# Hybrid decoder layer on one core: front projection in fp32 replaced by split fp32r operands in three products, taken column group by column group

### What does this kernel compute?

```python
u = rms_norm(h, norm_mix_w)                       # h: 16 meta rows and 512 rows of x, 1024 wide
a_q, a_ckv, i_q, i_k, i_w, b_qkv, b_z, b_beta, b_a = jnp.split(u @ w_in, points, axis=-1)   # 3408 columns
q = apply_rope(rms_norm(a_q.reshape(B, T, A_HEADS, A_HEAD_DIM), q_norm_w), cos_a, sin_a)
k, v = jnp.split(rms_norm(a_ckv, kv_norm_w) @ w_kv_up, 2, axis=-1)
k = apply_rope(rms_norm(k.reshape(B, T, A_HEADS, A_HEAD_DIM), k_norm_w), cos_a, sin_a)
q_idx = apply_rope(i_q.reshape(B, T, IDX_HEADS, IDX_DIM), cos_i, sin_i)
k_idx = apply_rope(i_k[:, :, None, :], cos_i, sin_i)[:, :, 0]
o_a = sparse_index_attention(q, k, v, q_idx, k_idx, w_idx).reshape(B, T, A_WIDTH)
o_b = gated_deltanet(b_qkv, b_z, b_beta, b_a, conv_w, a_log, dt_bias, delta_norm_w)
h = h + jnp.concatenate([o_a, o_b], axis=-1) @ w_out
return h + moe_ffn(rms_norm(h, norm_ffn_w), w_router, b_router, w_gate_up, b_gate_up, w_down, b_down)
```

### What does the change do?

Every weight group of the projection (512 columns, or 336) is split in SBUF: ScalarE writes a rounded fp32r copy (`round_in`), VectorE the remainder over the raw weights (`low_in`), in 26 pieces of 128x1024 (the last two 128x1344). The normalized rows are split in the same way at the transposes, so that each product becomes three: high by high, low by high, high by low. The gain `norm_mix_w` moves from the copy out of PSUM into the row scaling ahead of the transposes, all five of which now come first. The second part no longer goes tile by tile but in 18 units of one column group and one token tile; squares with accumulation, square roots with scale and bias and the copies out of the transposes are on ScalarE, `pre` and `rp` have two or three copies, and the rotation is cut into 16 jobs of at most 8 heads, whose transposes are issued behind the products of later units. Loads are reordered: only the identity comes ahead of the weights, two groups are loaded while the units run, and x is loaded a second time for the residual after the last unit.

```diff
--- before.py
+++ after.py
@@ -176,7 +176,18 @@
...
+        RAW_SLOT, HI_SLOT = (0, 1, 2, 3, 0, 3, 0), (4, 5, 4, 5, 4, 5, 4)
...
+        def in_piece(n):
+            g = min(n // 4, 6)
+            size = 1024 if g < 6 else KD * NPROJ // 2
+            return g, slice(size * (n - 4 * g), size * (n - 4 * g) + size)
...
+        UNITS = [(3, t) for t in range(5)] + [(4, t) for t in range(1, 5)] + [(5, t) for t in range(1, 5)] + [(6, t) for t in range(5)]
...
+                sp.dma_start(x_rows[t], x[0, P * t:P * t + P, :]).then_inc(x_in[t + 1], 16)
+            sp.dma_start(kc[:, K_ID:K_ID + P], konst[:, K_ID:K_ID + P]).then_inc(ident_in, 16)
+            for s in range(2):
+                sp.dma_start(w_group(s), w_in0[:, :, C_BQKV + 512 * s:C_BQKV + 512 * s + 512]).then_inc(slot_in[s], 16)
+            sp.dma_start(kc[:, K_UI:], konst[:, K_UI:]).then_inc(konst_in, 16)
+            sp.dma_start(w_group(2), w_in0[:, :, C_BQKV + 1024:C_BQKV + 1536]).then_inc(slot_in[2], 16)
+            sp.dma_start(w_group(3), w_in0[:, :, 512:1024]).then_inc(slot_in[3], 16)
+            sp.wait_ge(conv_ps, 8)
+            sp.dma_start(w_group(0), w_in0[:, :, C_Z:C_Z + 512]).then_inc(slot_in[0], 16)
+            sp.wait_ge(conv_ps, 16)
+            sp.dma_start(wkv, w_kv_up[0].rearrange("(k p) n -> p k n", p=P)).then_inc(slot_in[1], 16)
+            sp.wait_ge(proj_ps, 5)
+            sp.dma_start(w_group(3), w_in0[:, :, 0:512]).then_inc(slot_in[3], 16)
+            sp.wait_ge(proj_ps, 9)
+            sp.dma_start(gC[:, :, 0:328], w_in0[:, :, 1024:1352]).then_inc(slot_in[0], 16)
...
+            def round_in(n):
+                g, cols = in_piece(n)
+                s = RAW_SLOT[g]
+                act_e.wait_ge(slot_in[s], (16, 16, 16, 16, 32, 32, 64)[g])
+                if g == 1:
+                    act_e.wait_ge(d_u, 5)
+                elif g in (2, 3, 4):
+                    act_e.wait_ge(conv_ps, 8 * (g - 1))
+                elif g > 4:
+                    act_e.wait_ge(proj_ps, (5, 9)[g - 5])
+                A(slot_r[HI_SLOT[g]][:, cols], slot(s)[:, cols], ACT.Copy).then_inc(in_hi, 1)
...
+            for n in range(4):
+                round_in(n)
+            for t in range(5):
+                at, n = tok_cols[t]
+                for half in range(2):
+                    act_e.wait_ge(u_T, 2 * t + half + 1)
+                    A(u_hi[:, 4 * half:4 * half + 4, at:at + n],
+                      ps[(2 * t + half) % 8][:, :].rearrange("p (k c) -> p k c", k=4)[:, :, 0:n], ACT.Copy).then_inc(u_hi_ready, 1)
...
+                for n in SPLIT_AT.get(m, ()):
+                    round_in(n)
...
+            def low_in(n):
+                g, cols = in_piece(n)
+                s = RAW_SLOT[g]
+                dve.wait_ge(in_hi, n + 1)
+                V.tensor_tensor(slot_r[s][:, cols], slot(s)[:, cols], f32(slot_r[HI_SLOT[g]][:, cols]), ALU.subtract).then_inc(in_lo, 1)
...
+                own(V.scalar_tensor_tensor(out=utmp[t][0:n, :], in0=src, scalar=rsA[0:n, t:t + 1], in1=ffnw[0:n, :], op0=ALU.mult,
+                                           op1=ALU.mult), d_u, wait=False)
+            dve.wait_ge(d_u, 5)
+            for n in range(4):
+                low_in(n)
...
+                    dve.wait_ge(u_hi_ready, 2 * t + half + 1)
...
+                    own(V.tensor_tensor(u_lo_front_k[:, 4 * half:4 * half + ks, at:at + n], four[:, 0:ks, 0:n],
+                                        f32(u_hi[:, 4 * half:4 * half + ks, at:at + n]), ALU.subtract), u_evac, wait=False)
...
+            dve.wait_ge(colw_T, 1)
...
+            low_in(16)
+            latent(0)
+            low_in(17)
+            latent(1)
+            low_in(18)
+            low_in(19)
+            latent(2)
+            keys(0)
+            latent(3)
+            keys(1)
...
+            pe.wait_ge(u_evac, 15)
             for m in range(12):
-                s = m // 4
-                pe.wait_ge(slot_in[s], 16)
+                g = m // 4
+                w_h, w_l = in_hi_lo(g)
+                cols = slice(P * (m % 4), P * (m % 4) + P)
+                pe.wait_ge(in_lo, 4 * g + 4)
...
                 for half in range(2):
+                    o, at = ps[4 + 2 * (m % 2) + half][:, 0:264], 264 * half
                     for k in range(KD):
-                        i = M(ps[4 + 2 * (m % 2) + half][:, 0:264], w_group(s)[:, k, P * (m % 4):P * (m % 4) + P],
-                              uT[:, k, 264 * half:264 * half + 264], start=(k == 0), stop=(k == KD - 1))
+                        M(o, w_h[:, k, cols], u_hi[:, k, at:at + 264], start=(k == 0), stop=False)
+                        M(o, w_l[:, k, cols], u_hi[:, k, at:at + 264], start=False, stop=False)
+                        i = M(o, w_h[:, k, cols], u_lo(k, at, 264), start=False, stop=(k == KD - 1))
                     i.then_inc(conv_ps, 1)
-                if m % 4 == 3:
-                    pe.wait_ge(conv_ps, 2 * m + 2)
-                    pe.sem_inc(group_used, 1)
...
-            def project(t):
...
-                for b, (w, c0, c1) in enumerate(((w_group(3), 0, 512), (w_group(4), 0, 512), (gC, 0, NPROJ), (w_group(0), 0, 512))):
...
-                    for k in range(KD):
-                        i = M(ps[b][0:n, c0:c1], uT[:, k, at:at + n], w[:, k, c0:c1], start=(k == 0), stop=(k == KD - 1))
...
+            def project(u):
+                g, t = UNITS[u]
+                if u == 3:
+                    pe.wait_ge(d_ssqc, 1)
+                if u >= 4:
+                    freed_by, was = UNITS[u - 4]
+                    if freed_by == 3:
+                        pe.wait_ge(d_ckv, was + 1)
+                    elif freed_by == 4:
+                        pe.wait_ge(a_z, was)
+                    elif freed_by == 5:
+                        pe.wait_ge(d_q, was)
+                    else:
+                        pe.wait_ge(a_c6, was + 1)
+                pe.wait_ge(in_lo, (16, 20, 24, 26)[g - 3])
+                w_h, w_l = in_hi_lo(g)
+                at = tok_cols[t][0]
+                c0, c1 = (0, 512 if g < 6 else NPROJ)
+                if t == 0:
+                    c0, c1 = (0, 256) if g == 3 else (320, NPROJ)
+                o = ps[u % 4][:, c0:c1]
+                for k in range(KD):
+                    M(o, u_hi[:, k, at:at + P], w_h[:, k, c0:c1], start=(k == 0), stop=False)
+                    M(o, u_hi[:, k, at:at + P], w_l[:, k, c0:c1], start=False, stop=False)
+                    i = M(o, u_lo(k, at, P), w_h[:, k, c0:c1], start=False, stop=(k == KD - 1))
+                i.then_inc(proj_ps, 1)
...
+                pe.wait_ge(a_ckvT, 2 * t + 2)
+                if t:
+                    pe.wait_ge(kv_free, t)
+                else:
+                    pe.wait_ge(slot_in[1], 32)
                 for b in range(2):
                     for k in range(2):
                         i = M(ps[5 + b][0:n, :], ckvT[k][:, 0:n], wkv[:, k, 512 * b:512 * b + 512], start=(k == 0), stop=(k == 1))
-                    i.then_inc(kv_ps, 1)
-                if t < NT:
-                    project(t + 1)
-                pe.wait_ge(d_rope, t + 1)
-                pe.wait_ge(a_proj, 2 * t + 2)
...
+            project(0)
+            project(1)
+            turn_latent(0)
+            project(2)
+            project_kv(0)
+            turn_latent(1)
+            project(3)
+            project_kv(1)
+            turn_latent(2)
+            turn(0)
...
+            project_kv(2)
+            turn_latent(3)
...
+                project(13 + t)
+                turn(10 + t)
+            turn(15)
...
```

More of the change, by code:

```diff
@@ L195, in hybrid_layer, with in_hi_lo @@
         zs = slot(2, 2048).rearrange("p (t d) -> p t d", t=NT)
[L196 to L199, removed]
+        x_rows = [slot(5, D, D * t) for t in range(NT)]
+        pre = [slot(2, 512, 2048 + 576 * b).rearrange("p (a d) -> p a d", a=8) for b in range(2)]
+        preA = [slot(2, 256, 3200 + 256 * b).rearrange("p (a d) -> p a d", a=4) for b in range(3)]
+        rp = [slot(1, 640, 2048 + 640 * b).rearrange("p (a d) -> p a d", a=10) for b in range(3)]
+        ckv = h[:, 7 * T:7 * T + 256]
+        RAW_SLOT, HI_SLOT = (0, 1, 2, 3, 0, 3, 0), (4, 5, 4, 5, 4, 5, 4)
+        slot_r = [place(f"slot_r{s}", 4096 * s, 4096, F32R) for s in range(6)]
+        PIECES = 26
+        def in_piece(n):
+            g = min(n // 4, 6)
+            size = 1024 if g < 6 else KD * NPROJ // 2
+            return g, slice(size * (n - 4 * g), size * (n - 4 * g) + size)
+        def in_hi_lo(g):
+            n = 512 if g < 6 else NPROJ
+            return [slot_r[x[g]][:, 0:KD * n].rearrange("p (k n) -> p k n", k=KD) for x in (HI_SLOT, RAW_SLOT)]
+        UNITS = [(3, t) for t in range(5)] + [(4, t) for t in range(1, 5)] + [(5, t) for t in range(1, 5)] + [(6, t) for t in range(5)]
+        ROPES = [("k", t) for t in range(5)] + [("a", t) for t in range(2, 5)] + [("q", t) for t in range(1, 5)] + [("c", t) for t in range(1, 5)]
         square_out = r2[:, 5120:6144]
@@ L410, in _ @@
```

(303 more changed lines are left out.)

177 lines of the change are left out of this document (62 added, 115 removed).

### What does the profiler show before the change?

The page is one execution under the profiler, slowest core; times in us unless marked ns, Lnnn a source line. Parts: engine busy times, 40 slices in busy tenths (PEclk is TensorE's granted clock), DMA queues, the critical chain, the costliest instruction groups (busy, mean ns, idle before and its releaser), DMA issues.

```text
span 2054.7 us, 26878 instructions
## 1 busy us (share of the span) xinstructions
PE 1878.8 (91%) x7947; PEld 1381.5 (67%) x7947; DVE 1419.4 (69%) x1984; ACT 1060.7 (52%) x1428; POOL 235.9 (11%) x288
## 2 busy tenths in 40 slices
PE   5998775667799989999999999999999999999996
PEld 4854332667667456777777777777777777777774
DVE  3332444566783246888888888888888888888886
ACT  2211113111332124777777767777777677677774
POOL 0000000113000001121111111211211112112111
PEclk9999885788755886999999999999999999999998
DMA  9100002000000516999999999999999999999998
GB/s 312 62 1 0 0 0 82 1 1 21 1 0 1 179 41 188 359 337 377 373 347 376 356 364 376 342 376 374 341 377 361 356 376 346 370 375 344 378 368 315
DMA packets 140555, 490.78 MB, mean 239 GB/s; under 512 B 16850, under 2 KB 17956, under 8 KB 140292
## 3 DMA queue, kind: packets, MB, share of 16 engines
q1 hardware_dynamic: 128608, 447.08, 57.5%
q0 software_dynamic: 11776, 43.15, 8.0%
q10 hardware_dynamic: 132, 0.03, 0.0%
HBM read 466.62 MB, written 26.74 MB: 240 GB/s over the span
## 4 chain that ended last, share of the span: by engine, by line
PE 52%; DMA 20%; DVE 14%; SPq 4%; issue 4%; ACT 4%; DVEq 0%; POOL 0%; ACTq 0%; POOLq 0%
DMA ring<-in_w_down 18%; PE psum L1657 6%; PE psum L1659 5%; PE psum L1658 5%; PE psum L1353 5%; PE psum L1322 4%; DVE w_lo L1238 4%; SPq L435 4%; PE psum L1645 3%; PE psum L1567 3%; ACT w_hi L710 2%; PE psum L1369 2%; PE psum L1536 2%; DMA ring<-in_w_gate_up 1%; PE psum L1631 1%
## 5 line engine op out<-in xcount | busy, mean ns | idle before, releaser
L1238 DVE TENSOR_TENSOR w_lo<-ring,w_hi 128x1024 fp32r<-128x1024 f32 x698 | 823.3, 1221 | 194.7 <-ACT w_hi L710 190.9
L710 ACT ACTIVATE w_hi<-ring 128x1024 fp32r<-128x1024 f32 x698 | 715.9, 1055 | 154.4 <-DMA ring<-in_w_gate_up 70.8
L1657 PE MATMUL psum<-w_hi,xe_hi 128*128 128x512 f32 x924 | 390.8, 423 | 0.0
L1659 PE MATMUL psum<-w_hi,xe_lo 128*128 128x512 f32 x924 | 361.3, 391 | 0.0
L1658 PE MATMUL psum<-w_lo,xe_hi 128*128 128x512 f32 x924 | 360.3, 390 | 0.0
L1658 PEld LDWEIGHTS psum<-w_lo,xe_hi 128*128 128x128 f32 x924 | 173.9, 188 | 49.5 <-issue 16.1
L1657 PEld LDWEIGHTS psum<-w_hi,xe_hi 128*128 128x128 f32 x924 | 173.8, 188 | 49.3 <-issue 14.8
L1657 PE MATMUL psum<-w_hi,actT_hi 128*128 128x512 f32 x462 | 201.9, 437 | 0.3
L1659 PEld LDWEIGHTS psum<-w_hi,xe_lo 128*128 128x128 f32 x924 | 173.4, 188 | 37.7
L1658 PE MATMUL psum<-w_lo,actT_hi 128*128 128x512 f32 x462 | 182.9, 396 | 0.0
L1659 PE MATMUL psum<-w_hi,actT_lo 128*128 128x512 f32 x462 | 182.1, 394 | 0.0
(11 more groups left out here) (353 smaller groups left out, 2377.9 us busy)
## 6 DMA issues: line engine op xcount, KB each, us to landing
ring<-in_w_gate_up SPq DMA_DIRECT2D x540, 512.0 KB, 9.8
ring<-in_w_down SPq DMA_DIRECT2D x264, 512.0 KB, 10.2
ring<-in_w_in SPq DMA_DIRECT2D x6, 2048.0 KB, 20.8
ring<-in_w_out SPq DMA_DIRECT2D x2, 2048.0 KB, 10.7
acc<-h POOLq DMA_DIRECT2D x8, 512.0 KB, 5.1
h<-in_x SPq DMA_DIRECT2D x4, 512.0 KB, 7.7
xs<-r POOLq DMA_DIRECT2D x4, 512.0 KB, 2.9
out<-acc SPq DMA_DIRECT2D x4, 512.0 KB, 5.7
```

The costliest lines, as they stand in the source:

```text
L710: A(w_hi[s % RING][:, :], raw_piece(n), ACT.Copy).then_inc(w_hi_ready, 1)
L1238: V.tensor_tensor(w_lo[s % RING][:, :], raw_piece(split_piece_number(s)), f32(w_hi[s % RING][:, :]), ALU.subtract)\
L1657: M(o, hi[:, kk], wh[:, c], start=False, stop=False)
L1659: ins = M(o, lo[:, kk], wh[:, c], start=False, stop=(k == 7))
```

### How fast was the old version?

| what | value |
|---|---|
| median of the timed runs | 2056.35 us |
| the profiled execution's own time, and its span | 2056.45 us, 2054.7 us |
| TensorE busy, whole span | 1878.8 us (91%) |
| VectorE busy, whole span | 1419.4 us (69%) |
| ScalarE busy, whole span | 1060.7 us (52%) |
| first product of the projection starts | 29.33 us |
| first product of the second part (five token tiles) starts | 125.75 us |
| first product of the indexer starts | 317.31 us |
| VectorE, the convolution's multiply-add, 128x528 (L828) | 769 ns each |
| VectorE, copy of `u` out of PSUM, 128x512 (L819) | 690 ns each |

### Faster or slower?

The edit saved 3.9% of the run time.

The change takes 1974.07 us (median of 4 runs, 1971.71 to 1978.31) against 2055.76 us for the kernel before on the same chip: ratio 0.9605, 95% interval 0.9588 to 0.9623. The profiled execution has a span of 1971.3 us against 2054.7 us, 83.4 us less.

The account below looks back on a forecast made before the run. Products bind the front's first part, products and then a serial VectorE and ScalarE chain its second; 8 - 15 - 68 - 6 = -81 us gives 1975 us, range 1953 to 2000.

Parts of the forecast that it names:

- the start: Before the projection's first product: four splits on VectorE, 4.9 us, and five dearer row scalings delay it by some 8 us.
- the indexer: After the front the indexer may start at a higher clock, worth about 6 us.
- strongest rival: fp32r products at half clock throughout: the two parts take 72 and 88 us more, kernel some 2135 us; slower given 0.03.
- The first part: Convolution's 12 blocks, bound by products: 48 a block at about 0.125 us, with sums of squares about 81 us, 15 less.
- The second part: Five token tiles: 112 us of products and transposes, rotations behind products, 123 us in all instead of 191.6, 68 less.
- stalls and tail: In the second part: a tail of 5 us and some 6 us of stalls on top of 112 us.
- The latent products: In the second part, once the clock is full: about 3.3 us instead of 6.5, five times.
- the ten splits: In the second part: ten splits of 1.2 us each fit VectorE's idle time.
- The rest: After the front, the experts' loop keeps its pace; no term for it in the sum.

### Why was the prediction right?

The prediction said 1975 us and the kernel takes 1974.07; the fit to 1 us is in part luck: the start came out 3 us shorter than forecast, the indexer gave nothing of the 6 us expected, and 5 us that no step had forecast turned up in the rest of the trace. Its strongest rival, split products at half clock throughout and 2135 us, did not come: the granted clock was 0.97 and 0.96 in the two parts of the projection.

**The main cause.** The five token tiles of the projection took 191.6 us in the kernel before, and TensorE was idle for 44.8 of them because it waited for a serial chain on VectorE and ScalarE: 24.4 us for the normalized latents, 10.8 us for rotated heads, 6.8 us for the transposed latents. The change issues that chain's transposes behind products of later units. The stretch takes 122.5 us, TensorE is idle for 6.6 of them instead of 44.8, and its clock rose from 0.85 to 0.96. With the new order and fp32 products (the splits still made, their low parts unused) the kernel took 2006.86 us, 50.6 less than the kernel before on the chip of these runs (2057.45 us); with three fp32r products in the old order (rounded weights, no low parts made) it took 2021.94 us, 35.5 less, and there the three waits stood at 24.2, 10.8 and 6.8 us. With the new units and split products but 13 of the 16 rotation chains waited for before the next unit, it took 2096.01 us, more than before. The overlap is the larger half of the gain and the cheaper products the smaller one.

**The first part (12 blocks of the convolution), forecast at 81 us, 15 less: right, 82.6 us, 13.8 less.** A block of 48 products of 264 columns takes 5.98 us. The prediction had 6.0, from 0.125 us a product; the 0.234 us of a 512-column product would give 0.121 us in proportion to the columns, and it gave no working for the rest, which the measured 0.1246 us bears out. The clock explains the 1.6 us that are missing: TensorE had little to do between 25 and 35 us, its clock fell to 0.50, and the first products took 0.22 us each until about 39.5 us, some 24 of them, 2.3 us in all. The windows (us, PE busy, clock, DMA share, GB/s) show it:

```profile
25.00:30.00 5.00, 1.71 (x9) 0.93 1.02 406
30.00:35.00 5.00, 2.10 (x10) 0.50 1.05 387
35.00:40.00 5.00, 5.00 (x27) 0.55 0.78 286
40.00:45.00 5.00, 5.00 (x44) 1.00 0.01 3
```

An fp32 block takes 7.23 us for 16 products, 0.452 us each, 3.6 times one fp32r product (0.1246 us). The Trainium skill says, in "FP8 and Floating Point Precision", section "TensorE Precision Notes", that true FP32 takes four passes through the array; the trace comes near it with 3.6. Three fp32r products cost 0.374 us against 0.452 us, 17% less.

**The second part (the five token tiles, now 18 units), forecast at 123 us, 68 less: right, 122.5 us, 69.1 less.** The forecast had 112 us of work on TensorE and 11 us of stalls and tail. Measured are 115.9 us busy and 6.6 us idle, so the sum fits better than its terms. Some 2 us of the busy time are eleven products at 0.43 instead of 0.234 us, at half clock, after TensorE had waited for a chain and been busy for only 2.27 us between 190 and 195 us. The latent products took 17.3 us (forecast 16.5), and from the last projection product at 234 us to the indexer it is about 5 us, as forecast; nearly 4 us of the idle time lie in this tail. TensorE never waited for one of the ten splits there, as said. What the forecast did not separate is that of the 54 us that the new order takes off this stretch with fp32 products, 38 are idle time and 15 are the same fp32 instructions at a higher clock. The Trainium skill's "TensorE: Matmul & The Clock Gate", section "Loop structure matters more than you think", says that VectorE's copies out of PSUM do no harm to the clock as long as the next products follow at once; the trace agrees, at 0.96 with VectorE busy for 72.4 of 122.5 us.

**The start, forecast 8 us longer: right in kind, too large, 4.9 us.** From the first row scaling to the first product it went from 9.4 to 16.1 us. The chain after (start us, us, what) has the scalings, four splits and the remainders of the rows one after the other on VectorE:

```profile
18.10 3.57 DVE r L1001 x3
21.70 2.47 DVE r L1001 x2
24.19 4.63 DVE slot_r L993 x4
29.15 1.06 DVE u_lo_front L1012 x2
```

The chain before has the constants and then the first scaling:

```profile
3.49 15.38 DMA kc<-in_konst
...
19.91 0.75 DVE r L810
```

The forecast missed the left end: the first scaling no longer waits for the constants to land (18.9 us before), since only the identity is loaded ahead, so it starts at 18.10 instead of 19.91 us. That is 1.8 of the 3.1 us; the other 1.3 us are that the stretch from there on grew by 6.7 us and not by 8.

**The indexer, forecast 6 us shorter for a higher clock: wrong, no change.** It takes 29.60 us in both traces, at a clock of 0.50 both times. Its window before and after:

```profile
317.30:346.90 29.60, 23.83 (x48) 10.06 (x48) 16.38 (x33) 10.69 (x25) 0.00 (x0) 0.50 0.35 130
239.30:268.90 29.60, 23.82 (x48) 10.06 (x48) 16.37 (x33) 10.70 (x25) 0.00 (x0) 0.50 0.51 193
```

After the last unit TensorE waits for the last chain and is busy for only 1.61 of the 5 us from 235 on, at a mean clock of 0.75, and from 240 us on it is at 0.50. The indexer itself has gaps for ScalarE, and the clock did not come back in it.

**The rest, forecast unchanged: 5.4 us less in the trace.** From the indexer's first product to the end it is 1737.4 us before and 1732.0 after. TensorE has 7048 instructions there in every trace. With the old order and split products it took 1739.5 us, with the new order and fp32 products 1737.2, with the new order and one of the three products left out 1735.9, and with the chains waited for 1735.5 us. Part of the difference lies in the output projection: of its four tiles, two took 16.13 and 15.95 us before and two 14.00, and after only one took 15.98 us and three 14.00. The two kernels in the old order lie a little above the four in the new one, with one profile each, so the cause of the 5.4 us stays open. It stood in for the indexer's missing 6 us.

### What carries over to other kernels?

Where TensorE waits for a short serial chain on other engines once per tile, price the overlap by its idle time in that stage plus what the fallen clock costs on its busy time there; here 38 and 15 us, measured with fp32 products in both orders, more than the 30 us that the cheaper products give in the new order. Finer units and more buffers by themselves lose if nearly every chain is still waited for (2096 us): the gain comes with an order on all three engines in which the next products are issued first. Whether it could be had with fewer buffers was not tested. Three fp32r products in place of one fp32 product save 17% of product time when the splits fit beside them; where four of the splits stand in VectorE's chain ahead of the first product, they are paid in full (4.6 us here).

### What did the runs show of the hardware?

A new stationary operand of 128x128 for every 264 moving columns leaves TensorE no gap in fp32r: in the convolution's blocks it was busy for 82.56 of 82.56 us, with PEld, the weight load beside it, busy for 81.3. Products follow each other every 0.1246 us there, 0.47 ns a column, against 0.234 us and 0.46 ns a column for 512 columns. The Trainium skill's "TensorE: Matmul & The Clock Gate", section "Back-to-back issue gap", has N / 2.4 + 2.5 ns for an isolated product of N columns at full clock, and an estimate by it for 264 columns is 112.5 ns. The trace has 124.6 ns in a stream of products with their loads, and it decides.

The clock did not rise again in the indexer: TensorE was busy for 23.8 of 29.6 us there and stayed at 0.50. At the start of the projection it was busy without a gap, and the clock was 0.55 from 35 to 40 us and 1.00 from 40 to 45 us. The kernel that waits for 13 of its 16 rotation chains ran the token tiles at 0.79 and paid 33.5 us more of busy time for the same instructions than the change.
